# Attention scores of two steps in one group of matmuls, with another spread of the gate groups and other weight slots

### What does this kernel compute?

```python
q = rmsnorm(q) * q_g; k = rmsnorm(k) * k_g            # (B,S,H,2,64)
logits = einsum('bqhmd,bkhmd->bhmqk', qb, kb) * d ** -0.5 + bias
p = softmax(where(mask, logits, -inf))                # two maps per head, m = 0, 1
attn = p[:, :, 0] - lam * p[:, :, 1]
o = einsum('bhqk,bkhe->bqhe', attn, vb)               # v is 128 wide
gates = sigmoid(proj[..., COL_GATE:])                 # 2 x 1024 columns of the same input projection
merged = gates[0] * (rmsnorm(o)*sub_g*(1-lam_init) @ w_a) + gates[1] * (spatial_gating(gelu(u), gelu(v)) @ w_b)
```

### What was edited?

In heads 0 to 6 the scores of steps i+2 and i+3 are one task of eight matmuls (one signal at its end), placed ahead of the value matmuls of step i; head 7 stays with single steps. The gate units per head change from 4, 4, 8, 8, 8, 8, 6, 10 to 6, 6, 7, 7, 6, 6, 6, 12. The last gate slice is loaded behind the last attention slice, and the slots of attention and gate slices are set by hand; before, they followed from the place in the list modulo 3.

```diff
--- before.py
+++ after.py
@@ -347,7 +347,7 @@
         order.append(("ada", nxt))
         nxt += 1
     order += [("att", 0), ("gate", 0), ("att", 1), ("att", 2), ("gate", 1), ("att", 3), ("att", 4), ("gate", 2), ("att", 5),
-              ("att", 6), ("gate", 3), ("att", 7)]
+              ("att", 6), ("att", 7), ("gate", 3)]
     order += [("u", 0), ("gv", 0), ("gv", 1), ("u", 1)]
     for i in range(4):
         order.append(("ab", i))
@@ -370,6 +370,10 @@
             slots[key] = (0, 1, 2, 0)[key[1]]
         elif key[0] == "wo":
             slots[key] = (1, 2)[key[1]]
+        elif key[0] == "att":
+            slots[key] = (2, 0, 2, 1, 2, 0, 2, 0)[key[1]]
+        elif key[0] == "gate":
+            slots[key] = (1, 0, 1, 2)[key[1]]
         elif key[0] == "ffn2":
             slots[key] = key[1] % NSLOT
         n += 1
@@ -1069,28 +1073,36 @@
 
             steps = [(h, Qb, jp) for h in range(H) for Qb in range(8) for jp in range(Qb + 1)]
 
-            def emit_S(step):
+            def emit_S(group):
+                ts = None
+                parts = []
+                for gi_, (h, Qb, jp) in enumerate(group):
+                    qT, kT = qTs[h % 2], kTs[h % 2]
+                    qk_tok, v_tok = ready[h]
+                    q0 = Qb * 256
+                    diag = jp == Qb
+                    _, sbk, _ = Sb.next()
+                    n = 0
+                    for jj in range(2):
+                        qs = 128 if (diag and jj == 1) else 0
+                        j = 2 * jp + jj
+                        w = 256 - qs
+                        for m in range(2):
+                            d = qk_tok[Qb] + qk_tok[jp] + bank_rd[sbk] + bank_rd[sbk + 1] if n == 0 else ()
+                            ts = B.op("pe", lambda e, m=m, j=j, jj=jj, qs=qs, w=w, sbk=sbk, q0=q0, kT=kT, qT=qT: e.matmul(
+                                psum[:, sbk + m, jj * 256:jj * 256 + w], kT[64 * m:64 * m + 64, j * 128:(j + 1) * 128],
+                                qT[64 * m:64 * m + 64, q0 + qs:q0 + 256], start=True, stop=True),
+                                deps=d, signal=(jj == 1 and m == 1 and gi_ == len(group) - 1),
+                                after=([chain["s"]] if n == 0 and gi_ == 0 else ()))
+                            n += 1
+                    bank_rd[sbk], bank_rd[sbk + 1] = [], []
+                    parts.append(sbk)
+                chain["s"] = ts
+                return [post_S(step, sbk, ts) for step, sbk in zip(group, parts)]
+
+            def post_S(step, sbk, ts):
                 h, Qb, jp = step
-                qT, kT = qTs[h % 2], kTs[h % 2]
-                qk_tok, v_tok = ready[h]
-                q0 = Qb * 256
                 diag = jp == Qb
-                _, sbk, _ = Sb.next()
-                ts = None
-                n = 0
-                for jj in range(2):
-                    qs = 128 if (diag and jj == 1) else 0
-                    j = 2 * jp + jj
-                    w = 256 - qs
-                    for m in range(2):
-                        d = qk_tok[Qb] + qk_tok[jp] + bank_rd[sbk] + bank_rd[sbk + 1] if n == 0 else ()
-                        ts = B.op("pe", lambda e, m=m, j=j, jj=jj, qs=qs, w=w, sbk=sbk, q0=q0: e.matmul(
-                            psum[:, sbk + m, jj * 256:jj * 256 + w], kT[64 * m:64 * m + 64, j * 128:(j + 1) * 128],
-                            qT[64 * m:64 * m + 64, q0 + qs:q0 + 256], start=True, stop=True),
-                            deps=d, signal=(jj == 1 and m == 1), after=([chain["s"]] if n == 0 else ()))
-                        n += 1
-                chain["s"] = ts
-                bank_rd[sbk], bank_rd[sbk + 1] = [], []
                 if (Qb, jp) == (7, 7):
                     busy[h % 2]["q"] = [ts]
                     busy[h % 2]["k"] = [ts]
@@ -1192,13 +1204,17 @@
                 bank_rd[pb].append(cp)
                 att_tok[Qb // 2].append(cp)
 
-            ahead = [emit_S(steps[0]), emit_S(steps[1])]
+            ahead = emit_S(steps[0:2])
             later = []
             for i, step in enumerate(steps):
+                pair = step[0] < H - 1
+                if pair and i % 2 == 0:
+                    nx = steps[i + 2:i + 4]
+                    ahead += emit_S(nx) if nx[0][0] < H - 1 else emit_S(nx[0:1]) + emit_S(nx[1:2])
                 cur = ahead.pop(0)
                 toks = emit_PV(step, cur)
-                if i + 2 < len(steps):
-                    ahead.append(emit_S(steps[i + 2]))
+                if not pair and i + 2 < len(steps):
+                    ahead += emit_S(steps[i + 2:i + 3])
                 h, Qb, jp = step
                 if jp == Qb:
                     info = fin_A(toks)
@@ -1212,7 +1228,7 @@
                 fn()
 
         gates = [(4 * i + cc, T) for i in range(4) for T in range(NT) for cc in range(4)]
-        n_gate = [4, 4, 8, 8, 8, 8, 6, 10]
+        n_gate = [6, 6, 7, 7, 6, 6, 6, 12]
         Pn_ = Pb
         Pb = Rot([0, 1, 2, 3])
         first = proj_units(0)
```

### What did one profiled run look like?

The page is one execution under the profiler, slowest core; times in us unless marked ns, Lnnn a source line. Parts: engine busy times, 40 slices in busy tenths (PEclk is TensorE's granted clock), DMA queues, the critical chain, the costliest instruction groups (busy, mean ns, idle before and its releaser), DMA issues.

```text
span 1962.0 us, 35705 instructions; the slowest of 8 cores (1954.7 to 1962.0 us)
## 1 busy us (share of the span) xinstructions
PE 1798.8 (92%) x12410; PEld 962.0 (49%) x12580; DVE 1125.6 (57%) x2045; ACT 746.8 (38%) x1218; POOL 347.6 (18%) x430
## 2 busy tenths in 40 slices
PE   0679999999978999999999989989997999999998
PEld 0334444444435766766766644444443444444443
DVE  0566666666685465455445421696646766666666
ACT  0541111111164666666666669842218111111110
POOL 0000000000004544355445320471000000000000
PEclk9799999999989999999999999999998999999999
DMA  9815332223364102102103225138861111221104
GB/s 185 193 28 84 70 71 54 54 54 74 74 172 106 28 25 61 50 34 66 50 34 66 50 67 129 23 76 152 214 160 33 33 33 33 40 58 33 33 1 172
DMA packets 47966, 145.79 MB, mean 74 GB/s; under 512 B 5640, under 2 KB 6832, under 8 KB 40880
## 3 DMA queue, kind: packets, MB, share of 16 engines
q0 software_dynamic: 8928, 74.45, 21.0%
q1 hardware_dynamic: 38864, 69.05, 11.9%
HBM read 184.37 MB, written 33.56 MB: 111 GB/s over the span
## 4 chain that ended last, share of the span: by engine, by line
PE 83%; DMA 6%; issue 4%; DVE 3%; ACT 3%; POOL 1%; DVEq 0%; SPq 0%; ACTq 0%; POOLq 0%
PE psum L567 72%; PE psum L1138 6%; PE psum L1087 4%; DMA arena<-wblob 3%; DMA arena<-xT 2%; PE psum L1002 1%; ACT arena L1100 1%; ACT arena L736 1%; DVE arena L729 1%; PE psum L1185 0%; DVE arena L1378 0%; DVE arena L803 0%; DVE arena L1113 0%; POOL arena L1382 0%; ACT arena L692 0%
## 5 line engine op out<-in xcount | busy, mean ns | idle before, releaser
L567 PE MATMUL psum<-arena 128*128 128x512 bf16 (+4 forms) x8698 | 1546.4, 334 | 137.3 <-DVE arena L708 34.6
L567 PEld LDWEIGHTS psum<-arena 128*128 128x128 bf16 (+1 forms) x8868 | 772.8, 98 | 888.9 <-issue 193.0
L803 DVE SCALAR_TENSOR_TENSOR arena<-psum,arena 128x512 f32<-128x512 f32 x704 | 481.1, 743 | 29.0 <-PE psum L567 28.5
L779 ACT ACTIVATE arena<-psum 128x512 f32<-128x512 f32 x176 | 104.9, 597 | 753.2 <-PE psum L567 392.5
L1100 ACT ACTIVATE arena<-psum 128x1024 bf16<-128x1024 f32 (+1 forms) x288 | 273.1, 974 | 68.1 <-PE psum L1087 43.3
L782 DVE TENSOR_TENSOR arena<-arena,psum 128x512 bf16<-128x512 f32 x176 | 120.9, 688 | 308.4 <-PE psum L567 300.0
L192 POOL DMA_DIRECT2D arena<-wblob x62 | 33.9, 547 | 1118.7 <-PE psum L567 1021.6
L1138 PE MATMUL psum<-arena 128*128 128x129 bf16 x2176 | 172.8, 222 | 4.9 <-DVE arena L1157 2.5
L1138 PEld LDWEIGHTS psum<-arena 128*128 128x128 bf16 x2176 | 134.8, 99 | 40.2 <-issue 33.1
L1087 PE MATMUL psum<-arena 64*128 64x256 bf16 (+1 forms) x1152 | 106.8, 269 | 15.0 <-ACT arena L1100 9.3
L1113 DVE TENSOR_TENSOR arena<-arena 128x256 bf16<-128x256 bf16 (+1 forms) x184 | 75.1, 431 | 35.2 <-ACT arena L1100 13.1
(11 more groups left out here) (81 smaller groups left out, 788.5 us busy)
## 6 DMA issues: line engine op xcount, KB each, us to landing
arena<-wblob POOLq DMA_DIRECT2D x22, 1536.0 KB, 11.6
arena<-wblob POOLq DMA_DIRECT2D x32, 1024.0 KB, 10.0
zgate<-arena SPq DMA_DIRECT2D x64, 256.0 KB, 2.4
arena<-zgate SPq DMA_DIRECT2D x64, 256.0 KB, 10.4
arena<-xT SPq DMA_DIRECT2D x4, 2048.0 KB, 22.0
xspill<-arena SPq DMA_DIRECT2D x32, 256.0 KB, 4.6
arena<-xspill SPq DMA_DIRECT2D x8, 1024.0 KB, 18.2
outT<-arena SPq DMA_DIRECT2D x32, 256.0 KB, 2.2
```

Of the source, the lines that this page charges most:

```text
L567: e.matmul(out_ap, l, r, start=s0, stop=s1),
L779: ta = B.op("act", lambda e, sap=sap, gb=gb: e.activation(sap[:], psum[:, gb, :], AF.Silu), deps=sdeps + [tg])
L803: tx = B.op("dve", lambda e, d=d, db=db, tsl=tsl: e.scalar_tensor_tensor(xT[:, d, tsl], psum[:, db, :], hg[:, d:d + 1], xT[:, d, tsl], ALU ...
```

### How fast was the old version?

| | |
|---|---|
| median of 3 | 1965.01 us |
| the profiled execution | 1963.58 us, span of its slowest core 1962.0 us (others from 1954.7 us) |
| TensorE, VectorE, ScalarE, GpSimd busy | 92%, 57%, 38%, 18% of the span |
| attention on TensorE | first score matmul at 617.5 us, last at 1162.9 us |
| score matmuls (L1087) | 1152, 106.8 us busy, 15.0 us of idle before them, 9.3 us of it until an exponential ended |
| exponentials (L1100) | 288, 273.1 us busy, mean 0.974 us |
| value matmuls (L1138) | 2176, 172.8 us busy, 4.9 us of idle before them |
| fill in attention (L567) | blocks of seven recorded 512-column matmuls in 1.67 us |

### Did it help?

Run time went down by 0.61%.

The changed kernel is 0.6% faster: ratio 0.9939, 95% interval 0.9926 to 0.9953. The changed kernel takes 1953.4 us (1953.0, 1953.4, 1956.4) and the kernel before 1964.8 us, which is 11.3 us more. The profiled execution took 1956.44 us, the longest of those three, with cores from 1940.6 to 1954.9 us (before 1954.7 to 1962.0 us).

A forecast was written before the change was run, and what follows sets the result against it. TensorE was taken to set the time in attention heads 0 to 6 (busy 67.36 of 70 us, ScalarE 46.48). The terms -23 + 6 - 7.5 + 2.5 + 1 gave -21 us, so 1944 us, between 1932 and 1961 us.

The forecast's parts named there:

- The cost of changing between full and half array: Attention heads 0 to 6: joining 252 score steps into some 126 groups saves about 0.18 us of TensorE each, -23 us.
- New idle from waiting for two exponentials: Attention loop: two exponentials, about 1 us each, must both finish before the next scores start; +6 us of new idle.
- The first gate weights behind the last adaLN slice: Start of attention: these weights now load one adaLN slice later, so their 3.80 us wait grows; +2.5 us.
- The wait for the u weights: End of attention: TensorE's 6.12 us stand and slow matmuls after it; the new slot is free a head earlier, -7.5 us.
- Two more gate units in the last head: Last head of attention, less full than the others: the added units shift TensorE work there, about +1 us.
- The serial case named for slower: Attention: paired groups serialize with the exponentials, 126 pairs standing 0.35 us each, 44 us, giving 1982 us; slower had chance 0.10.

### Why was the prediction right in direction and range, and too large in size?

The prediction was 1944 us in 1932 to 1961 us, a gain of 21 us. Measured were 1953.4 us against 1964.8 us (medians), a gain of 11.3 us or 0.6%; the profiled cores gained 13.1 us on average.

The main cause of this outcome: joining the scores of two steps saves TensorE about 16 to 20 us of work, but only 6.5 us of it show in the length of attention, because 9.1 us of new idle and 4.5 us of lost clock open, most of it at the starts of the heads. Those 6.5 us are the difference between the changed kernel and the same kernel without the pairs, first to last score matmul (536.0 against 542.5 us). Beside it, attention starts 8.4 us later, and the part behind attention is 11 us shorter. Term by term:

- **The cost of changing between full and half array (predicted -23 us: 0.18 us for each of 126 groups less).** Right in mechanism; the price was about right and the count too high. With the pairs taken out of the changed kernel TensorE was busy 15.6 us longer in attention, about 20 us with the clock loss taken off (15.6 + 4.5, an estimate). With the pairs as the only change it was busy 11.5 us less than before, or 16.4 us with the clock loss taken off (11.5 + 8.9 - 4.0). The traces show 98 entries into the scores less, not 126 (252 before, 154 after), at about 0.2 us each. That the price came out near was in part luck. The group it was read from is on the diagonal, so its columns are 0.16 us and not the 0.21 us taken off; and all of the 0.12 us that eight value matmuls take over their columns was counted, though 0.04 us of it are there without scores behind them as well. Put right, both together give 0.19 us. The 0.21 us for a 512-column matmul are the 1.67 us block over eight matmuls; seven are recorded, and over seven it would be 0.24 us.
- **New idle from waiting for two exponentials (predicted +6 us).** The size was near (+7.4 us in attention, 26.2 to 33.6), but not the cause: that is luck. The waits for the exponential in front of the scores fell. The idle came mostly at the heads' starts, where query blocks of one to three steps end: transposes and the next block's value matmuls stand in TensorE's fixed order before VectorE, ScalarE and GpSimd have done their part. With those transposes entered 8 steps behind the block's last value matmuls, not 4, and with five buffers for their input in place of three (two weight slots put back in both kernels), idle fell from 33.7 to 22.6 us and the time from 1948.0 to 1937.0 us. Making only the first six steps of each head single did not remove it (33.6 to 32.1 us).
- **What was not in the sum at all: TensorE's clock.** At the start of one head TensorE was busy 1.68 us of 5, and in the next 5 us the granted clock stood at 0.50, its lower level of 1.2 GHz. The loss in attention was 4.0 us before, 4.5 us with the whole change, 8.9 us with the pairs alone, and 0.0 us with all of the change but the pairs. That is why pairs alone brought only 6.7 us of attention and 0.2% of time. The Trainium skill, page "TensorE: Matmul & The Clock Gate", section "HAM oscillation — how this bites in real kernels", warns of a fall of the clock behind one long idle gap. Here no single wait in that stretch was over 2.1 us and the clock fell all the same, among several waits close together. The measurement decides.
- **The first gate weights behind the last adaLN slice (predicted +2.5 us).** This is the step that failed most: the mean first score moved by 8.4 us. I priced the longer wait for the weights; what came was a new order. TensorE stood 6.29 us for GpSimd in front of the first transposes, with the eight gate groups, which could have covered it, behind them; before, they ran ahead. With two slot numbers back the old order and the old start returned (first score at 612.9 us). That it was the program's list scheduler, which found the weights late by its own clock, is how the program works and was not looked into. The time fell by 5.5 us to 1948.0 us, less than the 8.3 us of the start, because attention then took 3.9 us longer, 3.0 us of it clock. That differs so much from core to core that it may be chance.
- **The wait for the u weights (predicted -7.5 us).** It is gone, and the part behind the last score is 11 us shorter on average. With the pairs as the only change it is not shorter (800.3 against 799.5 us), and without the pairs it is (788.0 us), so this gain comes from the slots, the order of the slices and the gate spread, which were not tried apart. The prediction had the 6.12 us wait and some of the slow clock behind it; the clock loss from 1150 to 1210 us went from 3.6 to 1.1 us, and the last gate and value work now overlaps the first u groups.
- **Two more gate units in the last head (predicted +1 us).** Not borne out. Spread, slice order and slots without pairs made attention 3.9 us shorter, about the clock that came back (4.0 to 0.0 us lost). The last head, where 3.2 us of that had been lost, took 54.2 us before and 50.3 us in that kernel, from its first to its last score matmul.

The serial case named for slower (0.35 us standing per pair, 44 us) did not come: idle in attention rose by 7.4 us.

Open: what exactly makes the clock fall. With the late transposes it stayed full in six of the seven paired heads, with 0.8 to 3.9 us of idle in each, but with the pairs as the only change it fell in heads with 3.6 and 3.7 us. Without the pairs it stayed full in all of attention, with 24.5 us of idle. The late transposes were not tried without the pairs, so how much of their gain belongs to the paired kernel alone isn't known.

### What carries over to other kernels?

Where an order is fixed by a scheduler inside the program, a change of a buffer slot is also a change of order: before pricing a later load, look at which instruction will stand in front of the engine instead, and what that one waits for. When the bounding engine's work is cut, look at where several short dependent chains end close together, since the cut turns into standing there, and with TensorE the lower clock behind it takes more. Let an instruction that ends a long chain enter the order late enough for the chain; it cost two lines and gave 10.9 us, about as much as the whole change.

### What did the runs show of the hardware that I had not expected?

- The clock fell with no wait over 2.1 us: waits of 1.01, 0.38 and 2.07 us between short matmuls, TensorE busy 1.68 of 5 us, and the granted clock was 0.50 in the next 5 us and 0.83 in the 5 us after. Before the change the same was there in the last head (core 3: busy 2.48 of 5 us from 1110 us, the granted clock 0.66 in the next 5 us).
- A second group of four half-array score matmuls directly behind the first adds about 0.22 us, its columns alone. With value matmuls between, it costs about 0.2 us more: the scores take 0.325 us twice in place of 0.54 us once, and the eight value matmuls ahead of them 0.55 us in place of 0.47 us.
